# A hybrid decoder layer on eight cores: x block 2 issued earlier, its norm steps one unit on, four stores on another queue, the mixing sums ahead of the last v tile

### Which function is being tuned?

```python
def layer(...):
    h = rmsnorm(x, g_norm1) * (1.0 + sc1) + sh1
    mix, new_buf, chunk_v = mixer(h, ...)
    x = x + gt1 * mix
    h = rmsnorm(x, g_norm2) * (1.0 + sc2) + sh2
    gate, up = jnp.split(h @ w_ffn_in, 2, axis=-1)
    return x + gt2 * ((silu(gate) * up) @ w_ffn_out), ...

def mixer(h, ...):
    proj = h @ w_in + b_in
    z, glu_in, gates = jnp.split(proj, [2 * W_A, 2 * W_A + 2 * W_B], axis=-1)
    u, v = jnp.split(gelu(z), 2, axis=-1)
    v = layernorm(v, ln_v_g, ln_v_b)
    a = spatial_gating(u, v, w_s, b_s) @ w_pa + b_pa     # u * (tril(W_s) @ v + b_s) per 128 rows
    ga, gb = jnp.split(glu_in, 2, axis=-1)
    glu = ga * sigmoid(gb)
    cv, new_buf = causal_depthwise_conv(glu, conv_buf, conv_w, conv_b)     # width 31
    bb = silu(layernorm(cv, ln_c_g, ln_c_b)) @ w_pb + b_pb
    g_a, g_b = jnp.split(gates, 2, axis=-1)
    return (sigmoid(g_a) * a + sigmoid(g_b) * bb) @ w_o, new_buf, chunk_v
```

### What does the change do?

SyncE issues x block 2 when the last of the adaLN weight chunks has landed, where it waited for panel 3; GpSimd holds panels 6 and 7 back until x block 2 is there. The norm sum, root and scaling of blocks 2 and 3 come one GLU unit later. The `xg` stores of j = 4 to 7 are issued by SyncE. `mix_sums` moves ahead of the last v tile, into banks 4 to 7, and waits for the copies of convolution round 15 (`v_cp`, `v_cs`); the banks of the u and mix units are dealt anew. The order of VectorE's work stays.

```diff
@@ -54,9 +54,9 @@
 
 
 N1_SQUARE = {5: (2, 0, 4), 6: (2, 4, 8), 10: (3, 0, 8), 12: (4, 0, 4), 14: (4, 4, 8)}
-N1_SUM = {2: 8, 3: 12, 4: 16}
-N1_ROOT = {2: 9, 3: 13, 4: 17}
-N1_SCALE = {10: (2, 0, 3), 11: (2, 3, 6), 12: (2, 6, 8), 14: (3, 0, 4), 15: (3, 4, 8), 18: (4, 0, 3), 19: (4, 3, 6), 20: (4, 6, 8)}
+N1_SUM = {2: 9, 3: 13, 4: 16}
+N1_ROOT = {2: 10, 3: 14, 4: 17}
+N1_SCALE = {11: (2, 0, 3), 12: (2, 3, 6), 13: (2, 6, 8), 15: (3, 0, 4), 16: (3, 4, 8), 18: (4, 0, 3), 19: (4, 3, 6), 20: (4, 6, 8)}
 N1_SAMPLE = 21
 N1_BANK = (7, 6, 4, 5, 6)
 N1_COUNT = (8, 16, 17, 18, 19)
@@ -69,7 +69,7 @@
 
 SPREAD_AT = {23: 0, 25: 1}
 CONV_G = {31 + i: i for i in range(8)}
-STAGE_AT = {25: 0, 26: 1, 27: 2, 28: 3, 33: 4, 34: 5, 39: 6}
+STAGE_AT = {25: 0, 26: 1, 27: 2, 28: 3}
 CONV_V = {1 + 2 * i: 8 + i for i in range(8)}
 
 N_A5 = 52
@@ -518,7 +518,18 @@
         e.wait_ge(v_const, 1)
         e.wait_ge(v_sel, 3)
         e.wait_ge(v_br, 2)
+        def mix_sums():
+
+            e.wait_ge(p_ws, 3)
+            e.wait_ge(v_cp, 32)
+            e.wait_ge(v_cs, 16)
+            for kind in range(2):
+                mm(bank(4 + 2 * kind), onesb, (WT, WTS)[kind].rearrange("p g t -> p (g t)"), 0, 0)
+                mm(bank(5 + 2 * kind), onesb[32:34, :], BR[32:34, kind * 512:(kind + 1) * 512], 0, 0).then_inc(pe_bt, 1)
+
         for i, tt in enumerate(V_ORDER):
+            if i == NTT - 1:
+                mix_sums()
             if i >= 2:
                 e.wait_ge(a_v, i - 1)
             else:
@@ -537,25 +548,14 @@
                 conv_round(CONV_V[i])
 
 
-        def mix_sums():
-
-            e.wait_ge(p_ws, 3)
-            e.wait_ge(a_v, NTT)
-            for kind in range(2):
-                mm(bank(2 * kind), onesb, (WT, WTS)[kind].rearrange("p g t -> p (g t)"), 0, 0)
-                mm(bank(2 * kind + 1), onesb[32:34, :], BR[32:34, kind * 512:(kind + 1) * 512], 0, 0).then_inc(pe_bt, 1)
-
-        e.wait_ge(v_cs, 16)
-
-
-        UB, MB = (4, 5, 0, 1), (6, 7, 2, 3)
+        UB, MB = (2, 3, 0, 1), (4, 5, 6, 7)
 
         def mix(u):
             pair, st, j = unit(u)
             t, nt = TB[st]
             if u >= 4:
                 e.wait_ge(v_u, u - 3)
-            elif u >= 2:
+            elif u == 0:
                 e.wait_ge(v_bt, 2)
             if u == 0:
                 e.wait_ge(v_nb, NTT)
@@ -572,13 +572,11 @@
                 e.wait_ge(d_w[n % NRING], d_w_at(n))
             if u >= 4:
                 e.wait_ge(a_ug, u - 3)
-            elif u >= 2:
-                e.wait_ge(v_bt, 1)
+            else:
+                e.wait_ge(a_v, NTT - 1 + u // 2)
             for k in range(KC):
                 ins = mm(bank(UB[u % 4])[:, 0:w], cols(n)[:, k, (j % 2) * 128:(j % 2 + 1) * 128], hT[:, k, t0:t0 + w], k, KC - 1)
             ins.then_inc(pe_u, 1)
-            if u == 0:
-                mix_sums()
             if u >= 2:
                 mix(u - 2)
         mix(NG - 2)
@@ -609,10 +607,8 @@
                 e.wait_ge(d_w[ng % NRING], d_w_at(ng))
             if U >= 2:
                 e.wait_ge(a_sg, U - 1)
-            elif U == 0:
-                e.wait_ge(a_ug, 37)
             else:
-                e.wait_ge(v_u, 37)
+                e.wait_ge(v_u, 37 + 2 * U)
             for k in range(KC):
                 ins = mm(bank(bg)[:, 0:w], cols(ng)[:, k, (j % 2) * 128:(j % 2 + 1) * 128], hT[:, k, t0:t0 + w], k, KC - 1)
             ins.then_inc(pe_g, 1)
@@ -620,10 +616,8 @@
                 e.wait_ge(d_w[nl % NRING], d_w_at(nl))
             if U >= 2:
                 e.wait_ge(v_ab, U - 1)
-            elif U == 0:
-                e.wait_ge(a_ug, 38)
             else:
-                e.wait_ge(v_u, 38)
+                e.wait_ge(v_u, 38 + 2 * U)
             if br == 0:
                 e.wait_ge(p_u, 32 + 2 * st)
             elif u == 0:
@@ -881,7 +875,6 @@
                 spread(SPREAD_AT[n])
             if n in CONV_G:
                 conv_round(CONV_G[n])
-        stage(7)
 
 
         for i in range(NTT):
@@ -893,12 +886,13 @@
             act(VR[i % 3], PS[i % 2], AF.Gelu_apprx_tanh).then_inc(a_v, 1)
             if i in CONV_V:
                 conv_round(CONV_V[i])
+            if i == NTT - 2:
+                for kind in range(2):
+                    e.wait_ge(pe_bt, kind + 1)
+                    act(BSB[kind], bank(5 + 2 * kind), AF.Identity).then_inc(a_bsb, 1)
         store_sample(15)
 
 
-        for kind in range(2):
-            e.wait_ge(pe_bt, kind + 1)
-            act(BSB[kind], bank(2 * kind + 1), AF.Identity).then_inc(a_bsb, 1)
 
 
         for u in range(NG):
@@ -907,7 +901,7 @@
             e.wait_ge(pe_u, u + 1)
             if u >= 4:
                 e.wait_ge(p_u, u - 3)
-            act(UG[u % 4][:, 0:w], bank((4, 5, 0, 1)[u % 4])[:, 0:w], AF.Gelu_apprx_tanh, bias=vcol(j, R_BIN)).then_inc(a_ug, 1)
+            act(UG[u % 4][:, 0:w], bank((2, 3, 0, 1)[u % 4])[:, 0:w], AF.Gelu_apprx_tanh, bias=vcol(j, R_BIN)).then_inc(a_ug, 1)
 
 
         for U in range(2 * NG):
@@ -1222,7 +1216,7 @@
             e.wait_ge(a_bsb, kind + 1)
             for j in range(KC):
                 g = j // 2
-                ins = stt(BT[kind][:, j, :], bank(2 * kind)[:, g * 128:(g + 1) * 128], vcol(j, R_LVB), BSB[kind][:, g * 128:(g + 1) * 128],
+                ins = stt(BT[kind][:, j, :], bank(4 + 2 * kind)[:, g * 128:(g + 1) * 128], vcol(j, R_LVB), BSB[kind][:, g * 128:(g + 1) * 128],
                           ALU.mult, ALU.add)
             ins.then_inc(v_bt, 1)
 
@@ -1244,7 +1238,7 @@
             pair, st, j = unit(u)
             w = BLK[st][1]
             t, nt = TB[st]
-            pm = t3(bank((6, 7, 2, 3)[u % 4]), w)
+            pm = t3(bank((4, 5, 6, 7)[u % 4]), w)
             np_ = nt if st < 4 else 2
             e.wait_ge(pe_mix, u + 1)
             if u == 0:
@@ -1479,8 +1473,11 @@
         e.wait_ge(pe_ad, 8)
         for j in range(4):
             e.memset(STG[j][:, 8:16, 128:144], 0.0).then_inc(p_stz, 1)
-        for n in range(4, 8):
-            load(n)
+        load(4)
+        load(5)
+        e.wait_ge(d_xs[2][1], 16)
+        load(6)
+        load(7)
         add_norm1(2)
         e.wait_ge(d_xs[4][0], 16)
         e.dma_start(out=TAPS.rearrange("p g t -> p (g t)"), in_=wtap).then_inc(d_taps, 16)
@@ -1574,7 +1571,7 @@
         e.wait_ge(d_xs[0][3], 16)
         piece(1, 0)
         piece(1, 2)
-        e.wait_ge(d_w[3], 16)
+        e.wait_ge(d_ada[KC - 1], 16)
         for b in range(2, NST):
             if b == 3:
                 e.wait_ge(pe_ad, 8)
@@ -1605,7 +1602,16 @@
             e.wait_ge(v_glu, glu_last(j) + 1)
             e.dma_start(out=gf_out[:, j, :], in_=GF[j % 4]).then_inc(d_gf[j], 16)
 
+        def stage(j):
+
+            e.wait_ge(p_stz, KC)
+            e.wait_ge(v_glu, glu_last(j) + 1)
+            e.dma_start(out=XG[j * 128:(j + 1) * 128, :], in_=STG[j].rearrange("p q m -> p (q m)")).then_inc(d_xg[j], 16)
+
         for j in range(0, KC, 2):
+            if j >= 4:
+                stage(j)
+                stage(j + 1)
             gf_store(j)
             gf_store(j + 1)
             if j < 6:
```

### What does the profiler show before the change?

How to read it: one execution, slowest core, us unless ns; L and a number is a source line. 1 busy time by engine, 2 the same in 40 slices (tenths; PEclk the granted TensorE clock), 3 DMA queues, 4 the chain that set the end, 5 groups by cost and what they waited for, 6 DMA issues and landing times.

```text
span 1172.7 us, 19945 instructions; the slowest of 8 cores (1160.4 to 1172.7 us)
## 1 busy us (share of the span) xinstructions
PE 1135.1 (97%) x7096; PEld 627.0 (53%) x7096; DVE 536.5 (46%) x1060; ACT 417.1 (36%) x686; POOL 223.2 (19%) x288
## 2 busy tenths in 40 slices
PE   4889999999999999999999999999999999999997
PEld 1434576555565555555554545555555555555456
DVE  2445655787874444343445744222233222222376
ACT  4348655442332555612125763111000111111333
POOL 2124100233662000011116600100000000000442
PEclk9889999999999999999999999999999999999999
DMA  9996286341321222455564033611232221111034
GB/s 215 163 253 119 88 183 149 67 92 48 73 37 19 37 37 36 105 140 95 101 139 125 1 73 52 101 25 25 43 54 48 42 37 25 26 26 25 1 144 162
DMA packets 44263, 94.77 MB, mean 81 GB/s; under 512 B 21476, under 2 KB 24804, under 8 KB 43240
## 3 DMA queue, kind: packets, MB, share of 16 engines
q0 software_dynamic: 14400, 51.39, 26.2%
q1 hardware_dynamic: 25064, 34.25, 9.5%
q10 hardware_dynamic: 4704, 7.87, 2.1%
HBM read 129.28 MB, written 17.04 MB: 125 GB/s over the span
## 4 chain that ended last, share of the span: by engine, by line
PE 87%; DMA 7%; DVE 2%; POOL 1%; issue 1%; ACT 1%; ACTq 0%; DVEq 0%; SPq 0%; POOLq 0%
PE ps L384 80%; PE ps L534 5%; DMA W<-wp 4%; DMA xs<-xt 1%; DMA csd<-cvs 1%; PE ps L381 1%; POOL acx L1454 1%; PE ps L529 1%; DVE x1b L1013 1%; DVE xm L1010 0%; POOL adaw L1457 0%; ACT L771 0%; ACT h L771 0%; ACT sqx L771 0%; DVE bt L1013 0%
## 5 line engine op out<-in xcount | busy, mean ns | idle before, releaser
L384 PE MATMUL ps<-hT,W 128*128 128x384 bf16 (+1 forms) x1600 | 324.5, 353 | 2.8 <-ACT hT L771 1.3
L384 PE MATMUL ps<-h,W 128*128 128x384 bf16 (+1 forms) x1760 | 325.0, 348 | 0.5 <-DVE act L1010 0.5
L384 PEld LDWEIGHTS ps<-h,W 128*128 128x128 bf16 x1760 | 171.6, 98 | 151.8 <-issue 1.4
L384 PEld LDWEIGHTS ps<-hT,W 128*128 128x128 bf16 x1600 | 154.2, 99 | 135.3 <-issue 20.2
L1010 DVE TENSOR_TENSOR act<-ps,sg 128x384 bf16<-128x384 f32 (+1 forms) x110 | 67.1, 611 | 241.1 <-PE ps L384 234.6
L1405 POOL DMA_DIRECT2D W<-wp x90 | 49.0, 549 | 665.8 <-PE ps L384 619.9
L771 ACT ACTIVATE sg<-ps 128x384 f32<-128x384 f32 (+1 forms) x110 | 58.5, 532 | 323.3 <-PE ps L384 323.0
L384 PE MATMUL ps<-act,W 128*128 128x384 bf16 (+3 forms) x968 | 163.8, 331 | 0.1
L384 PEld LDWEIGHTS ps<-act,W 128*128 128x128 bf16 x968 | 91.4, 98 | 73.0 <-issue 2.2
L1013 DVE SCALAR_TENSOR_TENSOR x1b<-ps,modT,x1b 128x512 f32<-128x512 f32 (+3 forms) x128 | 78.8, 617 | 109.8 <-PE ps L384 108.9
L771 ACT ACTIVATE sgt<-ps,vecT 128x384 bf16<-128x384 f32 (+1 forms) x80 | 49.4, 623 | 150.9 <-PE ps L384 116.0
(11 more groups left out here) (121 smaller groups left out, 1032.4 us busy)
## 6 DMA issues: line engine op xcount, KB each, us to landing
W<-wp POOLq DMA_DIRECT2D x74, 512.0 KB, 7.7
W<-wp POOLq DMA_DIRECT2D x16, 352.0 KB, 4.2
y<-x1b SPq DMA_DIRECT2D x10, 512.0 KB, 2.8
xs<-xt SPq DMA_DIRECT2D x6, 768.0 KB, 19.9
xg<-stg ACTq DMA_DIRECT2D x8, 576.0 KB, 5.2
x<-xg SPq DMA_DIRECT2D x8, 576.0 KB, 7.8
x1b<-xt SPq DMA_DIRECT2D x3, 1536.0 KB, 17.9
adaw<-wada POOLq DMA_DIRECT2D x8, 512.0 KB, 15.1
```

What stands on the lines that cost most here:

```text
L384: return e.matmul(out, lhsT=lhsT, rhs=rhs, start=k == 0, stop=k == last)
```

### How fast was the old version?

| | |
|---|---|
| time, median of 3 runs | 1169.96 us (1169.6 to 1170.62) |
| the profiled execution | 1173.76 us, span 1172.7 us on its slowest core, core 1 |
| spans of the other cores | 1160.4 to 1167.3 us |
| TensorE, VectorE, ScalarE, GpSimd busy | 1135.1, 536.5, 417.1, 223.2 us |
| TensorE's wait for the squares `acx`, core 1 | 4.4 us in 2 waits, the longest 3.6 us |
| the second of them, at 99.66 us | 0.72 us; the 64 products behind it took 14.85 us |
| granted clock at 80 to 86 us, and at 183 to 187 us | 0.50, and 0.67 |
| landing of weight panel 3 | 57.67 us |
| the longest `csd` store, from issue to landing | 15.1 us (median 3.3 us) |
| TensorE's longest wait for `acx` on other cores | 2.4 to 4.3 us |
| TensorE's wait for `cvt` | 2.9 us on core 1; the other cores looked at had none |

### What did the forecast say?

TensorE, busy 97% of the span, was taken to bound the kernel. The terms -8.3 + 2 - 4.2 + 7 summed to -3.5 us, giving 1166.5 us, with a range of 1160 to 1173 us.

### Did it help?

Change in run time: +0.61%.

The changed kernel took 1176.93 us (median of 4 runs, 1175.51 to 1179.82) against 1170.29 us for the kernel before (4 runs, 1169.6 to 1171.13). The ratio is 1.0061, with a 95% interval of 1.0044 to 1.0078, so it is slower.

The account below looks back on a forecast made before the run.

Parts of the forecast that it names:

- gains of 12.5 us: Norm sums of x blocks 2 and 3, 8.3 us on every core, and the state store, 4.2 us on the slowest core.
- 2 us charged for a shared DMA load: Near 60 us: x block 2 shares the queues with panels 2 and 3; panel 3 is wanted near 61 us; 2 us lost.
- 7 us for the moved sums: At the last v tile: 17.4 us of standing where 11.6 us stood, 5.8 us more, plus 1.2 us of clock.
- the clock term of the sums: Behind the new TensorE stalls at the last v tile: 1.2 us of lost clock, added to 5.8 us of stalls.
- 8.3 us from the norm steps and the early x block: Norm sums: block 2's 3.65 us stall and 3.0 us of clock go, and block 3's 0.72 and 0.9 us.
- 4.2 us from the stores: State store behind xg stores in ScalarE's queue: TensorE's 2.92 us stall and 1.3 us of clock go, slowest core alone.
- strongest way to the other side: Panels 2 to 5 later than charged, TensorE stalls 6 us at 60 us; 3.0 us clock loss near 282 us: 1173 us.

### Why the forecast of a faster kernel was wrong

The forecast was 1166.5 us, 3.5 us faster, from gains of 12.5 us, 2 us charged for a shared DMA load and 7 us for the moved sums. The kernel came out 0.61% slower, at 1176.93 us. Three terms missed by about the same: the moved sums cost 10.6 us and not 7, the loads cost 5.3 us and not 2, and the gains were 9.2 us and not 12.5.

**The main cause is the new place of the mixing sums, and it costs 10.6 us.** With that part undone the changed kernel took 1166.76 us (ratio to the kernel before 0.997 where it had been 1.0061); with that part alone the kernel before took 1181.99 us (1.0091). Both are 0.91%, with intervals of 0.9955 to 0.9985 and 1.0065 to 1.0117. The sums, ahead of the last v tile, wait for copies that VectorE makes only after the statistics of the tile before, and the first mix waits for bias products that VectorE makes only after the statistics of the last tile. When only VectorE's order was altered, with the sums and banks left in their new place, the kernel took 1167.05 us (0.9977). So the cost comes from the order of VectorE's queue, which TensorE now has to wait for. The Trainium skill, "PSUM — Partial Sum Buffer", Engine vs sequencer instructions, says that the queues of ScalarE, VectorE and GpSimd are strictly first in, first out, and that matmuls start and complete in program order. The trace agrees: the last v tile, which needs none of the copies, started 5.3 us after the convolution round's end (270.76 to 276.05 us), 3.73 us of it waiting for them, and VectorE stood 8.34 us, for the last 5.9 us of which the inputs of the bias products were there.

**The step that failed first was the clock term of the sums.** The mechanism was named in the forecast, and the waits came as worked out: 3.6 us forecast for the copies and 3.7 us measured on most cores, with the first mix held until both bias products were there. The sum of the stalls was put at 5.8 us, and only 1.2 us was added for the clock. Measured were 10.6 us. The waits came to 3.7 us for the copies and 3.5 us for the bias products, where 1.1 us had stood, so 6.1 us more; that leaves about 4.5 us for the clock. From the end of the convolution round to the first mix were 11.6 us before and 19.3 us now (270.76 to 290.10 us), 7.7 us more. From the first mix to the third the kernel before took 3.5 us and the changed one 6.2 us (290.10 to 296.34 us), at a granted clock of 0.50 between 290 and 294 us: 2.7 us more, in a stretch that the forecast did not look at. The same trace had shown the price before the change, since 3.65 us of stall were followed by 3.0 us of lost clock; the forecast took the 3.0 us for one stall as a gain and put 1.2 us for two stalls on the side of the loss.

**The second step that failed was the one on the weight panels: the wrong panels were looked at.** The forecast charged 2 us for panels 2 and 3, which share the DMA engines with x block 2. No core waited for either. It put at nothing the other edge of the same edit: GpSimd's wait for x block 2 stands ahead of panels 6 and 7 in its queue. They were issued from 67.28 us, 15 us later than panels 4 and 5 on the slowest core, after the x blocks 3 and 4 and the cache copy that SyncE had issued from 52.84 us on. Panel 6 landed in time. For panel 7 TensorE waited 1.9 to 4.1 us on six of eight cores, and on the slowest 24 products then took 8.2 us instead of 5.2 us. Without that one wait of GpSimd, the hold, the changed kernel took 1171.76 us (1.0019), 4.9 us less; with the sums put back as well, 1160.72 us (0.9921), where the sums alone put back had given 0.997: 5.7 us. The Trainium skill, "DMA: Bandwidth & Descriptors", Issuing engines are not separate DMA queues, says that transfers from all issuing engines run on the same 16 DMA engines and interleave. The trace agrees: the DMA engines' busy share was 1.04 from 55 to 82 us, and panel 7 took 23.9 us to land.

**The third step that failed was the size of the gains.** The forecast had 8.3 us from the norm steps and the early x block, on every core, and 4.2 us from the stores. With the sums put back and the hold taken out, what is left of the change gave 0.79%, 9.2 us (interval 0.9898 to 0.9943). The stall for the squares is gone on every core. Four things in the 12.5 us do not hold, of which the first two overlap:

- They were read from one execution of 1173.76 us and taken off a median of 1170 us. Taken off that execution they give 1161.3 us, and the kernel with only these parts took 1160.72 us.
- 0.9 us of lost clock was put down to a second stall of 0.72 us at 99.66 us. But that stall began at 98.94 us, and the granted clock on that core (and on cores 0, 2 and 3) stood at 0.81 from 96 to 108 us, so it had fallen before. On core 7, which stood 1.40 us at the same place, the clock stayed at 1.00, and the 64 products behind took 13.12 us.
- Three of the eight cores (4, 6 and 7) had no second wait for the squares, so the 8.3 us did not stand on every core.
- TensorE now waits 1.0 to 1.4 us for the scaled rows `hT` ahead of the first GLU unit of x block 2, a term that the forecast did not have. The wait is on all 40 traced cores of the kernels with the later norm steps and early x block, and on none of the 24 without. These two parts were not tried apart.

The four stores by themselves gave a ratio of 0.999 (0.9956 to 1.0024), which alone can't be told from nothing. Six of its seven executions lie at 1165.43 to 1167.12 us, and the twelve of the kernel before beside them at 1167.12 to 1172.52 us; the seventh, 1181.56 us, had a clock of under 0.98 on four cores. That points to about 3 us of the 9.2 us and does not prove it. The wait that they were to remove did vanish: it is on none of 48 traced cores of kernels with these stores on SyncE, and on 3 of 16 without, and in both of their executions the slowest core was among them.

**The sum with the measured terms:** 9.2 us gained, about 5.3 us lost to the hold, 10.6 us lost to the sums. That is 6.7 us slower; the medians differ by 6.6 us. It closes in part by construction, since the same kernels give the terms. The forecast's strongest way to the other side had the dearer clock in it (3.0 us behind the new stall), and a stall of 6 us for late panels, but at 60 us and for other panels. It named 1173 us, and its terms add up to 1172.3 us (4 and 1.8 us on top of 1166.5 us). It was short of the 1176.93 us measured, since it priced the clock behind one new stall where there were two and kept the whole 12.5 us of gains.

### What carries over to other kernels?

When work moves ahead on the engine that sets the pace, read where the results that it waits for stand in the other engines' queues: the copies and bias products here were short, but behind statistics of a tile that came later. Price the clock behind a new stall as dearly as the clock behind an old one; here it came to about 4.5 us behind 6.1 us of added stalls. Take gains off the execution in which they were read, or look whether other executions have them too. And a wait put into a load queue to help one transfer delays every load behind it, here by 15 us: with the wait gone, the transfer that it protected still landed in time.

### What did the hardware show that was not expected?

The length of a stall did not tell whether the clock fell behind it. In the kernel with VectorE's order altered TensorE stood 1.35 us for the same copies, behind the same convolution round, on cores 1 and 5. On core 1 the granted clock stayed at 1.00 and the next eight products took 1.89 us; on core 5 it was 0.64 from 270 to 274 us and they took 3.11 us. The timelines of TensorE, 262 to 300 us, of core 1 and then of core 5:

```profile
270.14 0.38 PE L384 MATMUL ps<-WT,onesb 128*128 128x512 bf16 x1 [1.35 <-DVE cvs L1004]
271.63 1.89 PE L545 MATMUL ps<-W,hT 128*128 128x512 bf16 x8
```

```profile
269.12 0.38 PE L384 MATMUL ps<-WT,onesb 128*128 128x512 bf16 x1 [1.35 <-DVE cvs L1004]
270.61 3.11 PE L545 MATMUL ps<-W,hT 128*128 128x512 bf16 x8
```

On the slowest core, core 2, a stall of 1.66 us was followed by the lower clock too, 0.71 from 274 to 278 us. Its windows:

```profile
265.00:270.00 5.00, 4.42 (x59) 3.01 (x57) 3.36 (x7) 1.02 (x1) 1.26 (x2) 1.00 0.02 3
270.00:274.00 4.00, 2.91 (x10) 1.24 (x12) 3.90 (x10) 1.19 (x2) 1.18 (x2) 0.86 0.02 6
274.00:278.00 4.00, 4.00 (x14) 1.54 (x13) 2.98 (x12) 0.06 (x1) 0.00 (x0) 0.71 0.00 0
```

Behind large products it was no different. In the kernel before, stalls of 1.1 us for the bias products and, on core 6, of 2.93 us for the squares left the clock at 1.00, and the 64 products behind the latter took 13.98 us; on core 4 a stall of 2.42 us for the squares went with 0.50 from 78 to 80 us, and 63 products took 15.04 us. So the 3.0 us of lost clock behind a stall of 3.65 us is one outcome, and none at all was another for a stall of 2.93 us.

In the changed kernel the clock did not fall within its stall of 3.73 us: it stood at 1.00 in that window (270 to 274 us) and at 0.66 in the next one, when the products ran again.
